# A two-layer diffusion block: the modulation product in four column groups, partly inside a projection split into high and low parts

### Which function is being tuned?

```python
mp = modulation(c_ctx[None, :], w_mod[l], b_mod[l])   # silu(c) @ w_mod + b_mod, w_mod 1024 x 6144
ms = modulation(c, w_mod[l], b_mod[l])
hp = yp * (1 + mp[1]) + mp[0]
hs = ys * (1 + ms[1]) + ms[0]
...
p = jnp.einsum('bld,de->ble', h, w_in)                # w_in 1024 x 4096 in layer 0
q_a, f_fw, f_bw, i_a, g_a, q_b, k_b, v_b = jnp.split(p, EVEN_SPLITS, axis=-1)
```

### What does the change do?

- The modulation product is computed on slots of 128 input features by 2048 columns; four matmuls of 512 columns write partitions 0, 32, 64 and 96 of one bank (`mod_product`). Biases are added over all partitions, four 128x128 transposes bring the sums into columns.
- Only the first 2048 columns (shift and scale of the first input) are computed in "mod". The other 4096 are computed in "proj0", one slot after each of 16 output tiles.
- "h0" writes the input as a rounded high part and a low rest; "proj0" splits each weight unit likewise and makes three fp32r products. The 640 tokens of a feature-major tile are two halves of 320 columns.
- In "hgrn" layer 1's product takes 8 slots of 1536 columns a head, as four matmuls of 384 columns each, at other steps.
- The low part of the input lies in H, the second w_mod slots in Y, so the first norm loads x again.

```diff
+def mod_product(k, bank, slot, c, width=512):
+    for j in range(4):
+        last = k.nc.tensor.matmul(bank[32 * j:32 * j + 2, 0:width], k.silu_c[:, c, :], slot[:, width * j:width * (j + 1)],
+                                  start=(c == 0), stop=(c == KC - 1))
+    return last
...
 def phase_modulation(k, a):
...
-            with pe.Fori(0, MOD_UNITS // WSLOTS) as i:
-                for s in range(WSLOTS):
-                    pe.wait_ge(k.w_landed[s], i * 16 + 16)
-
-                    pe.wait_ge(row_ready, i * WSLOTS + (s - WSLOTS + 1 + LEAD))
-                    for c in range(KC):
-                        last = nc.tensor.matmul(k.bank(2 + s)[0:2, 0:UNIT], sc[:, c, :], k.wst[s][:, c, :],
-                                                start=(c == 0), stop=(c == KC - 1))
-                    last.then_inc(k.w_free, 1)
...
+            for c in range(KC):
+                pe.wait_ge(landed[c], 16)
+                last = mod_product(k, k.bank(3), slots[c], c)
+            last.then_inc(summed, 1)
+            pe.wait_ge(rows_ready, 1)
+            for b in range(4):
+                last = nc.tensor.transpose(k.bank(0)[:, b * P:(b + 1) * P], sums[:, b * P:(b + 1) * P], k.ident)
+            last.then_inc(turned, 1)
...
+def phase_modulate_split(k, l, shift, scale, tag):
...
+                nc.scalar.copy(k.hh[:, c, :], tmp[:, c % 2, :]).then_inc(high, 1)
...
+                nc.vector.tensor_tensor(k.hl[:, c, :], tmp[:, c % 2, :], k.hh[:, c, :], ALU.subtract).then_inc(low, 1)
...
 def phase_project_even(k, a):
...
+            for e in range(24):
+                u = e // 2
+                pe.wait_ge(low, u + 1)
+                if e >= 2:
+                    pe.wait_ge(a_out, e - 1)
+                    pe.wait_ge(b_out, e - 1)
+                cols = slice((e % 2) * P, (e % 2) * P + P)
+                for c in range(KC):
+                    wh, wl = k.wh[u % 2][:, c, cols], k.wl[u % 2][:, c, cols]
+                    for w, x in ((wh, k.hh), (wh, k.hl), (wl, k.hh)):
+                        for part in range(2):
+                            last = nc.tensor.matmul(k.bank(2 * part + e % 2)[:, 0:HALF], w, x[:, c, part * HALF:(part + 1) * HALF],
...
+                last.then_inc(done, 1)
+                if 2 <= e < 2 + MS:
+                    x = e - 2
+                    pe.wait_ge(m_landed[x % 2], 16 * (x // 2 + 1))
+                    mod_product(k, k.bank(4 + x // KC), slots[x % 2], x % KC).then_inc(m_done, 1)
...
+                    for c in range(KC):
+                        wh, wl = k.wh[u % 2][:, c, :], k.wl[u % 2][:, c, :]
+                        for x, w in ((k.hh, wh), (k.hh, wl), (k.hl, wh)):
+                            last = nc.tensor.matmul(k.bank(4 + g % 2)[:, 0:UNIT], x[:, c, tok], w,
...
+            def round_high(u):
+                act.wait_ge(landed[u % 2], 16 * (u // 2 + 1))
...
+                nc.scalar.copy(k.wh[u % 2], raw[u % 2]).then_inc(high, 1)
...
+            def round_low(u):
+                dve.wait_ge(high, u + 1)
+                nc.vector.tensor_tensor(k.wl[u % 2], raw[u % 2], k.wh[u % 2], ALU.subtract).then_inc(low, 1)
...
 def phase_hgrn(k, a):
...
-    halves_at = {-1: [0, 1, 2, 3], 0: [4], 1: [5], 2: [6], 3: [7], 4: [8], 5: [9], 6: [10], 7: [11]}
+    mod_at = {-1: [0, 1], 0: [2], 1: [3], 2: [4], 3: [5], 4: [6], 5: [7]}
...
+                    mod_product(k, k.bank(5), m_slots[x % MSLOTS], x, MOD_TILE).then_inc(S["m_done"], 1)
...
+            if l == 0 and which == 0:
+                for t in range(LAT_TILES):
+                    sp.dma_start(k.y[:, t, :], a["x_sample"][0, t * P:(t + 1) * P, :]).then_inc(S["y_in"], 16)
+                sp.dma_start(k.y[:, LAT_TILES, :], a["x_prompt"][0]).then_inc(S["y_in"], 16)
```

More of the change, by code:

```diff
@@ L97, in h, with rounded @@
         return self.at(self.H, 5120).rearrange("p (c n) -> p c n", c=KC)
+    def rounded(self, name, start, columns):
+        place = start + 53200 - AREA if start < AREA else start - AREA
+        return self.nc.alloc_sbuf_tensor_at(name, [P, columns], F32R, offset=self.base + 4 * place)[:, 0:columns]
     def tensor(self, stack, name, columns, dtype=F32):
@@ L183, with mod_slot, mod_block, bias_block @@
 N_IN0, N_OUT, N_IN1 = 16, 4, 6
-BASE_IN0 = MOD_UNITS
-BASE_OUT0 = BASE_IN0 + N_IN0
+BASE_OUT0 = 0
 BASE_IN1 = BASE_OUT0 + N_OUT
 BASE_OUT1 = BASE_IN1 + N_IN1
+GROUP = 2048
+def mod_slot(weight, l, group, c):
+    return weight[l, c * P:(c + 1) * P, group * GROUP:(group + 1) * GROUP]
+def mod_block(tile, j):
+    return tile[32 * j:32 * j + 2]
+def bias_block(a, l, group, j):
+    return bass.AP(tensor=a["b_mod"].tensor, offset=l * 6 * D + group * GROUP + 512 * j, ap=[[0, 2], [1, 512]])
+def mod_product(k, bank, slot, c, width=512):
[3 more added lines that the diff above has]
+    return last
+def mod_columns(k, group, bank):
+    dst = k.mod[0][:, 16 * group:16 * group + 16, :].rearrange("p (j b) g -> p b j g", j=4)
+    return k.nc.vector.tensor_copy(dst, bank.rearrange("p (b j r) -> p b j r", b=4, j=4)[:, :, :, 0:2])
 def phase_modulation(k, a):
     nc = k.nc
-    rows = k.at(k.scr, 128)
-    mrows, bias = k.at(k.RING, 6 * D)[0:2], k.at(k.RING + 6 * D, 6 * D)[0:2]
+    rows, bias, sums = k.at(k.scr, 128), k.at(k.scr + 128, 512), k.at(k.scr + 640, 512)
+    slots = [k.at(k.RING + GROUP * c, GROUP) for c in range(KC)]
     sc = k.silu_c
@@ L199, in phase_modulation @@
     rows_turned, cols_ready, sc_ready = k.sem("rows_turned"), k.sem("cols_ready"), k.sem("sc_ready")
-    LEAD = WSLOTS
-    bias_in, row_ready, mod_turned, rows_out = (k.sem(n) for n in ("bias_in", "row_ready", "mod_turned", "mod_rows_out"))
+    bias_in, cleared, summed, rows_ready, turned, columns = (
+        k.sem(n) for n in ("mod_bias_in", "mod_cleared", "mod_summed", "mod_rows_ready", "mod_turned", "mod_columns"))
+    landed = [k.sem(f"mod_landed{c}") for c in range(KC)]
+    k.in_landed = [k.sem(f"in_landed{s}") for s in range(2)]
     with nc.Block() as block:
@@ L214, in _ @@
             sp.dma_start(rows[ROW_DG:N_ROWS], a["diff_norm_g"]).then_inc(rows_in, 16)
-            for g in range(2):
-                sp.dma_start(bias[g:g + 1], a["b_mod"][0:1]).then_inc(bias_in, 16)
-            w = a["w_mod"][0].rearrange("(c p) (u n) -> u p c n", p=P, n=UNIT)
-            for s in range(WSLOTS):
[L219 to L224, removed]
+            for c in range(KC):
+                sp.dma_start(slots[c], mod_slot(a["w_mod"], 0, 0, c)).then_inc(landed[c], 16)
+            sp.wait_ge(cleared, 1)
+            for j in range(4):
+                sp.dma_start(mod_block(bias, j), bias_block(a, 0, 0, j)).then_inc(bias_in, 16)
             for t in range(LAT_TILES):
@@ L227, in _ @@
             sp.dma_start(k.y[:, LAT_TILES, :], a["x_prompt"][0]).then_inc(x_in, 16)
[L228 to L232, removed]
+            sp.dma_start(k.perm, a["perm"]).then_inc(consts_in, 16)
+            for s in range(2):
+                sp.dma_start(k.wst[s], in0_units(a)[s]).then_inc(k.in_landed[s], 16)
             sp.wait_ge(x_in, 16 * TILES)
+            sp.wait_ge(consts_in, 32)
         @block.tensor
         def _(pe):
-            pe.wait_ge(consts_in, 32)
+            pe.wait_ge(consts_in, 16)
             pe.wait_ge(rows_in, 96)
@@ L268, in _ @@
[L268 to L274, removed]
@@ L276, in _ @@
-            for part in (SC1, SC2):
-                nc.vector.tensor_scalar(k.mod[0][:, part:part + KC, :], k.mod[0][:, part:part + KC, :], 1.0, None, ALU.add)
+            dve.wait_ge(bias_in, 64)
+            dve.wait_ge(summed, 1)
+            nc.vector.tensor_tensor(sums, k.bank(3), bias, ALU.add).then_inc(rows_ready, 1)
+            dve.wait_ge(turned, 1)
+            mod_columns(k, 0, k.bank(0)).then_inc(columns, 1)
+            dve.wait_ge(columns, 1)
+            nc.vector.tensor_scalar(k.mod[0][:, SC1:SC1 + KC, :], k.mod[0][:, SC1:SC1 + KC, :], 1.0, None, ALU.add)
@@ new lines, in rounded_inputs, with _, round_high, subtract @@
+def rounded_inputs(k):
+    k.hh, k.hl = (k.rounded(n, at, 5120).rearrange("p (c n) -> p c n", c=KC) for n, at in (("h_high", k.MX), ("h_low", k.H)))
+    high, low = (k.rounded(n, at, 4096) for n, at in (("in_high", k.WST + 4096), ("in_low", 20480)))
+    k.wh, k.wl = ([x[:, 2048 * s:2048 * s + 2048].rearrange("p (c n) -> p c n", c=KC) for s in range(2)] for x in (high, low))
+def phase_modulate_split(k, l, shift, scale, tag):
+    nc = k.nc
+    turned, whole, lat_out, ctx_out, high, low = (
+        k.sem(f"{n}_{tag}") for n in ("turned", "whole", "lat_out", "ctx_out", "high", "low"))
+    tmp = k.at(k.scr + 1152, 2 * NT).rearrange("p (b n) -> p b n", b=2)
+    with nc.Block() as block:
+        @block.tensor
+        def _(pe):
+            for c in range(KC):
+                if c >= 2:
+                    pe.wait_ge(lat_out, c - 1)
+                    pe.wait_ge(ctx_out, c - 1)
+                for t in range(LAT_TILES):
```

(227 more changed lines are left out.)

44 lines of the change are left out of this document (18 added, 26 removed).

### What does the profiler show before the change?

The page is one execution under the profiler, slowest core; times in us unless marked ns, Lnnn a source line. Parts: engine busy times, 40 slices in busy tenths (PEclk is TensorE's granted clock), DMA queues, the critical chain, the costliest instruction groups (busy, mean ns, idle before and its releaser), DMA issues. The chain is left out here.

```text
span 2786.9 us, 30641 instructions
## 1 busy us (share of the span) xinstructions
PE 2249.1 (81%) x10891; PEld 1466.6 (53%) x10891; DVE 1582.3 (57%) x2136; ACT 1240.5 (45%) x1383; POOL 343.7 (12%) x296
## 2 busy tenths in 40 slices
PE   8899978887669339999999519777943999999990
PEld 3455664444348326666666315455732666666660
DVE  0100025554662458888888450278435888888874
ACT  0100022221350337777777430066230777777763
POOL 0000001111100301111111010100012011111111
PEclk9999999898789569999999859899975999999995
DMA  8511122331201369999999631200115999999964
GB/s 288 191 60 58 48 74 91 97 99 48 71 1 31 140 226 389 384 384 384 378 389 390 210 121 52 61 7 1 31 49 182 397 382 386 383 381 384 388 257 147
DMA packets 220653, 560.25 MB, mean 201 GB/s; under 512 B 18378, under 2 KB 104840, under 8 KB 220560
## 3 DMA queue, kind: packets, MB, share of 16 engines
q1 hardware_dynamic: 214420, 538.11, 51.9%
q0 software_dynamic: 6144, 20.98, 3.2%
HBM read 526.12 MB, written 32.94 MB: 201 GB/s over the span
## 5 line engine op out<-in xcount | busy, mean ns | idle before, releaser
L1885 DVE TENSOR_TENSOR low<-raw,high 128x2048 fp32r<-128x2048 f32 x288 | 654.2, 2285 | 60.5 <-ACT high L1811 60.5
L1811 ACT CAST high<-raw 128x2048 fp32r<-128x2048 f32 x288 | 551.2, 1915 | 161.8 <-PE psum L1762 152.1
L1760 PE MATMUL psum<-high,rows_split 128*80 128x512 f32 x1024 | 408.7, 399 | 12.7 <-DVE low L1885 12.7
L1761 PE MATMUL psum<-low,rows_split 128*80 128x512 f32 x1024 | 404.8, 395 | 0.0
L1762 PE MATMUL psum<-high,rows_split 128*80 128x512 f32 x1024 | 401.4, 392 | 0.0
L329 PE MATMUL psum<-area,memory 128*128 128x512 f32 x544 | 278.8, 594 | 4.2 <-SPq L349 1.6
L1885 DVE TENSOR_TENSOR low<-memory,high 128x2048 fp32r<-128x2048 f32 x96 | 219.4, 2286 | 20.2 <-ACT high L1811 20.2
L1811 ACT CAST high<-memory 128x2048 fp32r<-128x2048 f32 x96 | 183.1, 1908 | 70.5 <-PE psum L1762 64.0
L1760 PE MATMUL psum<-high,hid_split 128*80 128x512 f32 x512 | 203.1, 397 | 0.0
L1760 PEld LDWEIGHTS psum<-high,rows_split 128*80 128x80 f32 x1024 | 152.3, 149 | 94.7 <-DVE low L1885 14.6
L1761 PE MATMUL psum<-low,hid_split 128*80 128x512 f32 x512 | 201.4, 393 | 0.0
(11 more groups left out here) (237 smaller groups left out, 3202.3 us busy)
## 6 DMA issues: line engine op xcount, KB each, us to landing
raw<-in_w_exp_gate SPq DMA_DIRECT2D x64, 2048.0 KB, 11.2
raw<-in_w_exp_down SPq DMA_DIRECT2D x48, 2048.0 KB, 11.7
raw<-in_w_exp_up SPq DMA_DIRECT2D x32, 2048.0 KB, 11.7
memory<-in_w_exp_up SPq DMA_DIRECT2D x32, 2048.0 KB, 12.3
memory<-in_w_mod SPq DMA_DIRECT2D x48, 1024.0 KB, 5.2
memory<-in_w_exp_down SPq DMA_DIRECT2D x16, 2048.0 KB, 12.2
memory<-in_w_in_even SPq DMA_DIRECT2D x16, 1024.0 KB, 5.4
y_rows<-area SPq DMA_DIRECT2D x15, 512.0 KB, 2.6
```

The lines of the kernel that those rows point to most:

```text
L1760: nc.tensor.matmul(out, x, high[:, c, :], start=(h == 0 and c == 0), stop=False)
L1761: nc.tensor.matmul(out, x, low[:, c, :], start=False, stop=False)
L1811: nc.scalar.copy(dst, raw).then_inc(S["high"], 1)
L1885: nc.vector.tensor_tensor(out, raw, high, ALU.subtract).then_inc(S["low"], 1)
```

### How fast was the old version?

| what | value |
| --- | --- |
| median of three runs | 2788.87 us |
| profiled execution | 2789.13 us |
| its span | 2786.9 us |
| mean granted TensorE clock | 0.905 of full |
| TensorE, VectorE, ScalarE busy | 81%, 57%, 45% |
| from 0 to 97 us: TensorE busy, DMA share, rate | 97.00 us, 0.92, 301 GB/s |
| from 1100 to 1180 us (experts): rate | 383 GB/s |

### What was expected?

The prediction took TensorE to set the order of work where the change acts. It summed 2789 - 52 (front) - 24 (projection) - 24 (scan) + 4 (reloading y) = 2693 us, range 2655 to 2755.

### What happened to the run time?

Faster: a run takes 4.3% less time than it did.

The changed kernel took 2663.26 us, the median of four executions (2661.48 to 2692.51), against 2789.99 us before (2787.66 to 2791.65): ratio 0.9571, 95% interval 0.9505 to 0.9637. Run once more beside the experiments it took 2660.24 us (2659.67 to 2662.52), ratio 0.9532, interval 0.9516 to 0.9548.

A forecast was written before the change was run, and what follows sets the result against it.

The forecast's parts named there:

- four terms of the sum: Whole kernel: 52 us gained before the projection, 24 in it, 24 in the scan, 4 lost reloading y.
- the side-by-side case: Projection: four column groups at once, one modulation product takes 0.9 to 1.3 us, 16 together 14 to 20 us.
- the way to the other side: Column groups in series, rounded 320-column matmuls held to about 230 ns: projection 390 us, total about 2855 us; slower 0.05.
- Front, forecast 52 us: Ahead of the projection: its start moves from 116.67 us to 64 us, 52 us gained.
- the gaps: Ahead of the projection: the pauses between stages were expected to stay; no separate size given.
- Projection, forecast 24 us: Layer 0's projection: from 279 us to about 255 us, 24 us gained.
- the low end of the range: Projection: 16 modulation products with column groups side by side, together 14 to 20 us.
- The 4 us of first rounding: First rounding of weights: 4 us more ahead of the projection, and 4 us at the projection's start.
- the token part: Projection: 480 rounded matmuls of 256 columns at about 125 ns, 60 us.
- Scan, forecast 24 us: Scan stage: 6 us gained per head, 24 us in all.
- a shorter opening: Scan: the opening shrinks, beside eight steps per head losing about 1 us each; no separate size given.
- Reloading y, forecast 4 us lost: First norm: loading y again costs 4 us.

### Why was the prediction right, and which of its terms were off?

The prediction was 2693 us with a range of 2655 to 2755; the kernel took 2663.26 us. The direction held, and in the main the mechanism: the four column groups run side by side, and rounded products shorten the projection. All four terms of the sum were pessimistic, by 31 us together.

**Main cause.** The four matmuls of a modulation product, whose outputs lie on partitions 0, 32, 64 and 96, run at the same time. With the same work in one column group (all outputs on partitions 0 and 1) the kernel took 2750.38 us against 2660.24, so 90 of the 131 us gained (2791.11 before, in the same set) depend on this; by the profiled executions 6.2 lie ahead of the projection, 40.5 in it and 41.6 in the scan. A product of 4 x 512 fp32 columns holds TensorE for 0.97 us side by side and for about 3.5 in one group (a tile with its product takes 8.17 and 10.72 us), a factor of 3.6. The other 41 us remain with one column group: there the projection starts 53.4 us earlier than before, as two thirds of the product have left the stage ahead of it, and the projection and the scan are 7.7 and 5.0 us longer. With the projection left in fp32 the kernel took 2695.99 us; with all of the product ahead of the projection, but in column groups, 2687.98 us. These gains overlap and do not add up to 131.

The forecast gave the side-by-side case 0.9 to 1.3 us, and the four groups in series as the way to the other side; it named no row that decided between them, for the kernel before has none. The Trainium skill, page "TensorE: Matmul & The Clock Gate", section "Measured speedup vs the span model", gives a measured speedup of 2.38 for three column tiles with 512 columns; the factor of 3.6 for four, here in fp32 and with two rows of output each, agrees with it in kind.

**Front, forecast 52 us, measured 59.6.** The step that was mis-sized is the time at which the first 2048 columns are ready: 35 us in the forecast, 28.7 in the trace (first transpose of the sums), since the first slot landed at 8.33 us and the others about 2.5 us apart. From there to the first transpose of the input 4.4 us go by; before it was 10.2, and the forecast had kept the gaps. Against that stood a term sized too small: the modulation in high and low parts with the first rounding of weights takes 24.0 us from its first transpose to the projection's first matmul, against 9.3 before, 14.7 more where 9 were counted. The rounding of weights took 4.3 us, as counted; the modulation took 19.5 instead of 13, 2.35 us for each chunk of 128 features from the third on. There ScalarE, which writes a chunk and rounds it, and VectorE, which forms the low part, wait for each other by turns, as there are two buffers; more buffers were not tried.

The forecast also said that the modulation product of before needs three times as much of TensorE as its transfer would take. The 6144 columns are 25.2 MB, at the 383 GB/s of the expert stage an estimated 66 us, so 83 us of TensorE work are 1.3 times that; three times holds only against the third that stays ahead of the projection. No term of the sum used it. It matters for what the column groups can do there: with all of the product ahead of the projection and in column groups the transfers set the pace, and the projection began at 105.5 us instead of 116.7.

**Projection, forecast 24 us, measured 32.8.** The tile was right: 150 ns a matmul of 320 columns and 7.20 us a tile, as forecast. The products were right too, 0.97 us. Their 15.5 us together are at the low end of the range. Two terms were off. The 4 us of first rounding were counted in the front and here once more, an error of bookkeeping; and a rounded matmul of 256 columns takes 117 ns, not 125, so the token part takes 56.5 us, not 60.

**Scan, forecast 24 us, measured 36.6.** The mechanism was right: a step that held a product took 4.72 us and now takes 3.66, and one without a product 3.61, where TensorE waits for VectorE. But the forecast named eight such steps at about 1 us and a shorter opening, and then wrote 6 us a head; the scan gained 9.1 a head on average. In the third head the seven steps between the first and the eighth take 25.6 us instead of 33.1, and what lies ahead of them is 3.3 us shorter. With one column group in the scan alone the kernel took 2706.11 us and its scan 292.0 us, so the gain there is the groups' and not that of the other steps and slots.

**Reloading y, forecast 4 us lost.** The load runs under the output projection: from its first matmul to the router's it was 116.9 us before and is 117.3 now. All behind the scan is 2.3 us longer.

**The way to the other side** did not come: neither did the groups run in series, nor did weight loads of 128 columns hold the rounded matmuls (150 ns at 320 columns, 117 at 256). With all of the product in one column group, so in series, and the rest as changed, the kernel took 2750.38 us, still a gain.

### What carries over to other kernels?

An fp32 matmul with two output rows costs as much a column as one with 128 (1.72 ns in both: 3.52 us for 2048 columns, 8.81 us for the 5120 of an output tile), and four of them with outputs on partitions 0, 32, 64 and 96 take 0.97 us, where one of the four takes an estimated 0.88 (a quarter of 3.5); lay out the weights so that a slot feeds all four. Once it is so cheap, ask what then sets the pace of the stage (here the transfers ahead of the projection; in the scan VectorE and TensorE are within 0.05 us a step), and put the rest where that resource is idle. When the terms of a sum are written down, add them up one by one: two of this forecast's errors were a cost counted twice and a product of steps and gain that was not carried out.

### What did the hardware show that was not expected?

The weight load of each of the four column groups, though all use the same 128 rows of the array, did not put them in series: eight recorded matmuls with their loads take 0.97 us.

TensorE's mean granted clock in the scan fell from 0.89 before to 0.77, and to 0.69 in the one execution of 2692.51 us, while the scan became shorter. With one column group it was 0.86 to 0.87 and the scan 290 to 292 us long. Before the steps of a head TensorE now waits 7.1 to 8.7 us for VectorE where it had products to do, and the first steps run at 1.2 GHz: in the second head the step up to 402.96 us takes 6.70 us, the next, at 2.4 GHz, 3.66. That a less busy TensorE is the reason for the later rise was not tested.

The Trainium skill, page "TensorE: Matmul & The Clock Gate", section "What's actually happening", says that the clock gate is set by how busy TensorE has been. The means over the scan agree with it from kernel to kernel: TensorE is busy for 81% of the scan at 0.86 to 0.89 and for 72% at 0.77. Within one kernel the busy time does not tell the clock. The execution of 2692.51 us had 75% at 0.69, and in it TensorE was busy for all of this stretch at the lower clock (window, TensorE busy, and after POOL the granted clock, DMA share and rate):

```profile
540.00:560.00 20.00, 20.00 (x80) 12.38 (x79) 6.53 (x18) 3.45 (x6) 2.36 (x4) 0.50 0.00 0
```
